# A hybrid decoder block on eight cores: the first chunk of tokens in another order

## The diff under test

It touches chunk 0 alone. Its 28 projection units run in the order FIRST: recurrent units first, the gate units in two groups of four between them; the seven weight blocks are cast and written back in the order FIRST_CASTS, which follows that use. The gate results are copied raw out of PSUM by VectorE (`gcp`), and ScalarE takes their gelu in place, eight in a row. The projection turns through five banks instead of two. The running tile of each recurrent unit lies in the third x buffer, which is loaded later; ScalarE's scaled copy into it becomes a VectorE operation.

```diff
-POS = {**{("gel", j): j for j in range(8)}, **{k: 8 + n for n, k in enumerate(SEQ20)}}
+ORDER = [("gel", j) for j in range(8)] + SEQ20
+
+POS = {u: n for n, u in enumerate(ORDER)}
 POS_KINDS = ("gel", "xr", "gc", "v", "gb")
+FIRST = [("xr", 0), ("gc", 0), ("xr", 1), ("v", 0)] + ORDER[0:4] + [("xr", 2), ("gb", 0)] + ORDER[4:8]
+FIRST += [u for u in SEQ20 if u not in FIRST]
+FIRST_CASTS = (2, 0, 3, 1, 4, 5, 6)
+
+NTH = [{u: n for n, u in enumerate(FIRST)}] + [POS] * (NC - 1)
+
+USED = [1 + max(NTH[0][u] for u in ORDER[4 * b:4 * b + 4]) for b in range(7)]
+
+TURN = [(0, 1, 5, 6, 7)] + [(0, 1)] * (NC - 1)
...
+    if c == 0:
+        out = [("gel0", i) if kind == "gel" else (kind, i) for kind, i in FIRST] + out[out.index(("wo", 0)):]
...
-        gelu_unit(18.0 + 1.8 * k, 0, k)
+        put(56.0 + 0.7 * k, "gelu", 0, k)
     put(9.0, "rsA", 0, 0)
     for n in range(7):
-        put(22.0 + 6.5 * n, "keepM", 0, n)
+        put(22.0 + 6.5 * n, "keepM", 0, FIRST_CASTS[n])
     for k in range(3):
         put(72.0 + 6.5 * k, "keepM", 0, 7 + k)
-    base = 35.0
...
-            if c == 0 and kind == "xr":
-                now += 5.5
+            if c == 0 and kind == "xr" and i >= 3:
+                now = max(now, at["xr", i - 1] + 8.0)
             elif c == 0 and kind == "wo" and i == 0:
-                now = at["xr", 7] + 36.0
+                now = at["xr", 7] + 30.0
...
+        if c == 0:
+            for b in range(7):
+                end = max(at["gel0" if kind == "gel" else kind, i] for kind, i in ORDER[4 * b:4 * b + 4])
+                put(end + 0.05, "ldM", 0, b)
+                if b >= 3:
+                    put(end + 14.0, "keepW", 0, b - 3)
...
+            if kind == "gel0":
+                put(end - COST[kind], "gel", 0, i)
+                put(end + 0.2, "gcp", 0, i)
...
+                    u = max(u, u0 + 7.8)
+                u0 = u
...
+                u = max(u, 54.0 + 1.3 * i)
+                put(u + 9.7, "y", c, i)
+                put(u + 10.3, "sqR", c, i)
...
+        def lru_tiles(c, i):
+
+
+            if c == 0:
+                return X[2][:, i, :], X[2][:, i, :]
+            return acc_t[(8 * c + i) % NACC][:], gl[:, i, :]
+
+        def win_bank(c, n):
+            return banks[TURN[c][n % len(TURN[c])]]
+
...
+                        if c == 2:
+                            e.wait_ge(v_ysR, 8)
...
+                        if n == 0:
                             e.wait_ge(v_hnA, 8 * c + 8)
-                        if pos >= 2:
-                            wait_taken_out(c, pos - 2)
+                        if n >= len(TURN[c]):
+                            wait_taken_out(c, n - len(TURN[c]))
                         elif c > 0:
-                            e.wait_ge(v_wo, 8 * (c - 1) + 7 + pos)
+                            e.wait_ge(v_wo, 8 * (c - 1) + 7 + n)
...
                     elif kind == "gelu":
+                        if c == 0:
+                            e.wait_ge(v_gcp, i + 1)
+                            act(gl[:, i, :], gl[:, i, :], AF.Gelu_apprx_tanh).then_inc(a_gel, 1)
+                            continue
                         e.wait_ge(p_win, 28 * c + i + 1)
-                        if c > 0:
+                        if c == 1:
+                            e.wait_ge(g_y, i + 1)
+                        else:
                             e.wait_ge(v_ysR, 8 * (c - 1) + i + 1)
-                        elif i == 0:
-                            e.wait_ge(v_set, 6)
-                        act(gl[:, i, :], banks[i % 2][:], AF.Gelu_apprx_tanh).then_inc(a_gel, 1)
...
+                        act(xh_t[i % NXH][:, 3:515], win_bank(c, n)[:], AF.Copy).then_inc(a_xh, 1)
+                        if c > 0:
+                            if J >= 8 + NACC:
+                                e.wait_ge(g_y, J - NACC + 1)
+                                e.wait_ge(g_hst, J - NACC + 1)
+                            act(lru_tiles(c, i)[0], win_bank(c, n)[:], AF.Identity, scale=pv[:, PV_RW + 24 + i:PV_RW + 25 + i],
+                                bias=pv[:, PV_RB + i:PV_RB + i + 1]).then_inc(a_tap, 1)
...
+                    elif kind == "gcp":
+                        n = NTH[0]["gel", i]
+                        e.wait_ge(p_win, n + 1)
+                        e.tensor_copy(out=gl[:, i, :], in_=win_bank(0, n)[:]).then_inc(v_gcp, 1)
                     elif kind == "taps":
                         J = 8 * c + i
-                        xh, acc = xh_t[i % NXH], acc_t[J % NACC][:]
-                        e.wait_ge(a_tap, J + 1)
+                        xh, acc = xh_t[i % NXH], lru_tiles(c, i)[0]
+                        if c == 0:
+                            e.wait_ge(a_xh, i + 1)
+                            e.tensor_scalar(out=acc, in0=xh[:, 3:515], scalar1=pv[:, PV_RW + 24 + i:PV_RW + 25 + i],
+                                            scalar2=pv[:, PV_RB + i:PV_RB + i + 1], op0=ALU.mult, op1=ALU.add).then_inc(v_t0, 1)
+                            e.wait_ge(v_t0, i + 1)
+                        else:
+                            e.wait_ge(a_tap, 8 * (c - 1) + i + 1)
...
                     if n >= 7:
-                        e.wait_ge(p_win, 4 * (n - 7) + 4)
+                        e.wait_ge(p_win, USED[n - 7])
                         e.wait_ge(d_cast[n - 7], 16)
...
-                for n in range(7):
+                for n in FIRST_CASTS:
...
-                        e.tensor_tensor(out=gl[:, i, :], in0=acc_t[J % NACC][:], in1=gl[:, i, :], op=ALU.mult).then_inc(g_y, 1)
+                        acc, product = lru_tiles(c, i)
+                        if c == 0:
+                            e.wait_ge(g_hst, i + 1)
+                        e.tensor_tensor(out=product, in0=acc, in1=gl[:, i, :], op=ALU.mult).then_inc(g_y, 1)
```

More of the change, by code:

```diff
@@ L53 @@
 MLP_FREE = [16 * (n // 4) + (4, 8, 16, 16)[n % 4] for n in range(16)]
-COST = {"W": 1.73, "xr": 1.73, "gc": 1.73, "v": 1.73, "gb": 1.73, "gel": 1.73, "wo": 2.6}
+COST = {"W": 1.73, "xr": 1.73, "gc": 1.73, "v": 1.73, "gb": 1.73, "gel": 1.73, "gel0": 1.73, "wo": 2.6}
 def pe_units(c):
@@ L103, in program_order @@
         put(9.5 + 0.8 * k, "hnA", 0, k)
-        gelu_unit(18.0 + 1.8 * k, 0, k)
+        put(56.0 + 0.7 * k, "gelu", 0, k)
     put(9.0, "rsA", 0, 0)
     for n in range(7):
-        put(22.0 + 6.5 * n, "keepM", 0, n)
+        put(22.0 + 6.5 * n, "keepM", 0, FIRST_CASTS[n])
     for k in range(3):
         put(72.0 + 6.5 * k, "keepM", 0, 7 + k)
-    base = 35.0
+    base = 18.0
     for c in range(NC + 1):
@@ L126, in program_order @@
                 pos = POS[kind, i]
-                if pos % 4 == 3:
+                if c > 0 and pos % 4 == 3:
                     put(end + 0.05, "ldM", c, pos // 4)
-                    if c == 0 and pos // 4 >= 3:
-                        put(end + 14.0, "keepW", 0, pos // 4 - 3)
+            if kind == "gel0":
+                put(end - COST[kind], "gel", 0, i)
+                put(end + 0.2, "gcp", 0, i)
             if kind == "W":
@@ L148, in program_order @@
                 gelu_unit(end, c + 1, i)
+            elif kind == "xr" and c == 0:
+                put(end - 1.0, "pre", c, i)
+                put(end + 0.2, "xh", c, i)
+                put(end + 1.2, "his", c, i)
+                put(end + 1.1, "taps", c, i)
+                put(end + 3.6, "xrb", c, i)
+                put(end + 5.6, "bd", c, i)
+                u = end + 8.1
+                if i:
+                    u = max(u, u0 + 7.8)
+                u0 = u
+                put(u + 0.05, "exp1", c, i)
+                put(u + 0.05, "ln1", c, i)
+                put(u + 1.8, "exp2", c, i)
+                put(u + 3.4, "ln2", c, i)
+                put(u + 4.1, "st1", c, i)
+                put(u + 5.6, "exp3", c, i)
+                put(u + 5.4, "st2", c, i)
+                put(u + 9.6, "hst", c, i)
+                u = max(u, 54.0 + 1.3 * i)
+                put(u + 9.7, "y", c, i)
+                put(u + 10.3, "sqR", c, i)
+                put(u + 12.8, "ssR", c, i)
+                if i == 7:
+                    put(u + 12.7, "rsR", c, 0)
+                    for j in range(8):
+                        put(u + 15.1 + 0.8 * j, "ysR", c, j)
+                    for k in range(8):
+                        put(u + 1.2 + 1.7 * k, "sqA", c + 1, k)
+                        put(u + 3.4 + 1.7 * k, "ssA", c + 1, k)
+                    put(u + 17.9, "rsA", c + 1, 0)
             elif kind == "xr":
@@ L213, in program_order @@
                 put(45.0 + m, "ldX", 1, m)
-                put(base + 5.0 + m, "ldX", 2, m)
+                put(base - 24.0 + m, "ldX", 2, m)
             elif c + 2 < NC:
@@ L305, in build @@
         v_cv, v_ct, v_cy, v_ysR, v_ysC = sem("v_cv"), sem("v_ct"), sem("v_cy"), sem("v_ysR"), sem("v_ysC")
+        v_gcp, v_t0 = sem("v_gcp"), sem("v_t0")
         v_wo, v_add, v_fin = sem("v_wo"), sem("v_add"), sem("v_fin")
@@ L398, in _, with wait_taken_out @@
             def _(e):
-                def wait_taken_out(c, pos):
```

(71 more changed lines are left out.)

6 lines of the change are left out of this document (removed).

## The computation

```python
# x: (8, 4096, 1024) float32
h = rmsnorm(x, norm_mix_g[l])
u = jnp.einsum('bsd,dc->bsc', h, w_in[l])
gate_b, gate_c, v, x_r, g = jnp.split(u, split_pts, axis=-1)
y_conv = gate_b * causal_dwconv(gate_c * v, conv_w[l])
xr = causal_dwconv(x_r, rnn_conv_w[l]) + rnn_conv_b[l]
y_rnn = rg_lru(xr, w_a[l], b_a[l], w_x[l], b_x[l], lru_lambda[l])
y_rnn = y_rnn * jax.nn.gelu(g)
y = jnp.concatenate([rmsnorm(y_conv, g_norm_conv[l]),
                     rmsnorm(y_rnn, g_norm_rnn[l])], axis=-1)
x = x + jnp.einsum('bsc,cd->bsd', y, w_out[l])
h = rmsnorm(x, norm_mlp_g[l])
z = jnp.square(jax.nn.relu(jnp.einsum('bsd,df->bsf', h, w_mlp_in[l])))
x = x + jnp.einsum('bsf,fd->bsd', z, w_mlp_out[l])
...
return rmsnorm(x, final_norm_g)
```

## The kernel as it stood

| | before |
|---|---|
| time, median of 3 runs | 1741.71 us (1740.73 to 1741.92) |
| time of the profiled execution | 1740.18 us |
| its span, slowest core | 1738.6 us (cores 1729.9 to 1738.6) |
| TensorE busy | 1578.4 us, 91% |
| VectorE, ScalarE, GpSimd busy | 909.1, 883.5, 465.1 us |
| TensorE busy in the page's first four slices of 40 | 4, 5, 6, 7 tenths |
| DMA busy in the first four slices | 8, 9, 9, 7 tenths |
| mean granted TensorE clock over the span | 0.977 of full speed |

### Its profile

The page is one execution under the profiler, slowest core; times in us unless marked ns, Lnnn a source line. Parts: engine busy times, 40 slices in busy tenths (PEclk is TensorE's granted clock), DMA queues, the critical chain, the costliest instruction groups (busy, mean ns, idle before and its releaser), DMA issues.

```text
span 1738.6 us, 24827 instructions; the slowest of 8 cores (1729.9 to 1738.6 us)
## 1 busy us (share of the span) xinstructions
PE 1578.4 (91%) x7072; PEld 694.4 (40%) x7072; DVE 909.1 (52%) x1158; ACT 883.5 (51%) x1509; POOL 465.1 (27%) x610
## 2 busy tenths in 40 slices
PE   4567999999999998999999999999999999999997
PEld 1222344444434443444434444444434444344443
DVE  1465355636555375644557355563655446573322
ACT  3673566436662466625664356633666246642212
POOL 1220233213331133321332123321333113331321
PEclk9888999999999999999999999999999999999999
DMA  8997579957332463344623364333733345331632
GB/s 190 208 213 227 161 185 228 213 193 242 124 142 99 184 199 131 141 165 147 222 106 138 146 193 171 121 122 129 234 146 146 113 166 182 122 132 63 216 123 97
DMA packets 43331, 281.63 MB, mean 162 GB/s; under 512 B 4928, under 2 KB 4928, under 8 KB 13120
## 3 DMA queue, kind: packets, MB, share of 16 engines
q1 hardware_dynamic: 39456, 252.78, 41.0%
q0 software_dynamic: 3744, 27.26, 9.6%
HBM read 263.25 MB, written 44.04 MB: 177 GB/s over the span
## 4 chain that ended last, share of the span: by engine, by line
PE 46%; ACT 14%; DVE 13%; issue 12%; POOL 7%; DMA 6%; ACTq 1%; DVEq 0%; POOLq 0%; SPq 0%
PE bank L521 15%; PE bank L509 11%; PE bank L488 10%; PE bank L456 8%; ACT s_tr L527 6%; DVE s_acc L664 4%; DVE s_acc L707 4%; POOL s_gl L819 3%; DVE s_ti L703 3%; DMA s_fring<-wf 3%; DMA ws<-s_fring 2%; PE bank L417 2%; POOL s_z L833 2%; ACT s_rt L527 2%; ACT s_xh L527 1%
## 5 line engine op out<-in xcount | busy, mean ns | idle before, releaser
L521 PE MATMUL bank<-s_z,s_fring 128*128 128x512 bf16 x2048 | 481.6, 383 | 39.1 <-POOL s_z L833 33.9
L509 PE MATMUL bank<-s_hTb,s_fring 128*128 128x512 bf16 x2048 | 466.9, 379 | 12.7 <-DVE s_x L758 12.7
L833 POOL TENSOR_TENSOR s_z<-s_rt 128x512 bf16<-128x512 f32 x256 | 298.7, 1170 | 560.6 <-ACT s_rt L527 560.5
L456 PE MATMUL bank<-s_hTa,s_mring 128*128 128x512 bf16 x1664 | 399.1, 385 | 20.5 <-DMA s_mring<-wf 10.7
L521 PEld LDWEIGHTS bank<-s_z,s_fring 128*128 128x128 bf16 x2048 | 200.9, 98 | 293.8 <-issue 65.7
L758 DVE TENSOR_TENSOR s_x<-bank,s_x 128x512 f32<-128x512 f32 x256 | 171.8, 685 | 255.2 <-PE bank L521 255.0
L509 PEld LDWEIGHTS bank<-s_hTb,s_fring 128*128 128x128 bf16 x2048 | 199.2, 98 | 255.5 <-issue 19.2
L527 ACT ACTIVATE s_sq<-s_x 128x512 bf16<-128x512 f32 x192 | 119.3, 627 | 336.9 <-DVE s_x L747 208.6
L456 PEld LDWEIGHTS bank<-s_hTa,s_mring 128*128 128x128 bf16 x1664 | 164.9, 99 | 226.3 <-issue 38.7
L664 DVE SCALAR_TENSOR_TENSOR s_acc<-s_xh,s_pv,s_acc 128x512 f32<-128x512 f32 x192 | 160.9, 838 | 111.8 <-ACT s_acc L527 63.2
L527 ACT ACTIVATE s_rt<-bank 128x512 f32<-128x512 f32 x256 | 150.0, 590 | 122.0 <-PE bank L509 121.2
(11 more groups left out here) (58 smaller groups left out, 1149.8 us busy)
## 6 DMA issues: line engine op xcount, KB each, us to landing
s_fring<-ws SPq DMA_DIRECT2D x112, 1024.0 KB, 6.0
s_mring<-ws SPq DMA_DIRECT2D x70, 1024.0 KB, 6.7
s_fring<-wf POOLq DMA_DIRECT2D x20, 1024.0 KB, 17.0
ws<-s_fring SPq DMA_DIRECT2D x20, 1024.0 KB, 11.7
s_x<-x SPq DMA_DIRECT2D x32, 512.0 KB, 12.7
y<-s_x SPq DMA_DIRECT2D x32, 512.0 KB, 5.8
s_mring<-wf POOLq DMA_DIRECT2D x6, 1024.0 KB, 35.4
ws<-s_mring SPq DMA_DIRECT2D x6, 1024.0 KB, 26.2
```

The source lines that it names most:

```text
L456: mm = e.matmul(banks[pos % 2][:], lhsT=wv[:, k, k0:k0 + 128], rhs=hTa[:, k, :], start=(k == 0), stop=(k == 7))
L509: mm = e.matmul(bank[:], lhsT=wv[:, k, f0:f0 + 128], rhs=hTb[:, k, :], start=(k == 0), stop=(k == 7))
L521: mm = e.matmul(bank[:], lhsT=wv[:, f % 4, j * 128:(j + 1) * 128], rhs=zb[:, f, :], start=(f == 0), stop=(f == 7))
L833: e.tensor_tensor(out=zb[:, i % 8, :], in0=rt[n % NRT][:], in1=rt[n % NRT][:], op=ALU.mult).then_inc(g_z, 1)
```

## Expected

GpSimd's in-order wait for the fifth write-back was taken to bound the opening: two units of 9.8 us after about 110 us, last product near 130 instead of 136.5 us, 6.5 us saved; 1735 us, between 1722 and 1741.

## Timing with the edit

The kernel now needs 0.54% more time.

The changed kernel is slower: 1750.56 us (median; ratio to the kernel before 1.0054, 95% interval 1.0037 to 1.0072), against 1741.71 us. The profiled execution took 1750.56 us, its span 1749.0 us, 10.4 us longer than the 1738.6 us of before.

A forecast was written before the change was run, and what follows sets the result against it.

The forecast's parts named there:

- everything from the first output projection on shifts rigidly: Only the first chunk's mixer changes; all from the first output projection on, at 142.25 us before, moves by the same amount.
- GpSimd is released from the fifth write-back near 105 us: First chunk, GpSimd's in-order wait: released near 105 us again, since the cast and write-back order in time is kept.
- the first unit's early start: First chunk's recurrent units start at about 25 us; if only the start counted, up to 25 us would be saved.
- the place of the seventh unit's history copy behind that wait: On GpSimd, still behind the fifth write-back's wait; three products of 1.28 us go first, seventh unit's taps at about 110 us.
- the 5.8 us from the last product's start to the projection: End of the first chunk's mixer: the tail from last product to output projection stays 5.8 us.
- the units done when GpSimd is released from the fifth write-back: First chunk's recurrent units: six nearly through by about 110 us, where the kernel before had five; two left.
- The sum: First chunk: two units of 9.8 us left, last product near 130 us instead of 136.5 us, 6.5 us saved.
- The strongest way to a slower time: Deferred products, squares and gathered gelu pile up behind GpSimd's release, worked off on the path: 1745 us; slower: 0.08.

## Review

### Why the prediction was wrong

The main cause: the change puts all eight gate products behind weight casts that GpSimd, in order, may issue only when a write-back has landed, and the products' squares (taken for the norm), in ScalarE's order, hold a unit that needs no product. At GpSimd's release from the fifth write-back, 107.55 us, four scans had run, where the kernel before had five at 105.07 us; the last product came at 147.17 instead of 136.49 us. Of these 10.7 us, 2.5 us are the later release and 8.2 us the longer way from it to the last product (39.6 against 31.4 us), about one unit more. With the products back in place behind their scans (and their gelu in two groups of four, from 48.60 and 75.42 us), the rest of the change kept, the kernel took 1740.31 us, ratio to before 1.0006 (0.9996 to 1.0017). With the deferral kept and the casts and MLP write-backs moved out of the way on GpSimd and SyncE, it took 1740.99 us, 1.0008 (0.9987 to 1.0029). Either removes the loss (ratio 1.0054).

Point by point:

- That everything from the first output projection on shifts rigidly held: it began 10.7 us later (152.94 against 142.25 us; 10.1 us in the median of the cores), the profiled span grew by 10.4 us.
- That GpSimd is released from the fifth write-back near 105 us, as before (105.07 us), held: 107.55 us. So did the first unit's early start (first scan 45.52 against 66.49 us), the place of the seventh unit's history copy behind that wait (111.75 us) and the 5.8 us from the last product's start to the projection (152.94 - 147.17 = 5.8).
- The step that failed is that of the units done when GpSimd is released from the fifth write-back: "By then six units are nearly through, where the kernel before had five; two are left". Four were through. The lead of 21 us went in three places. The third and fourth units' history copies came right behind casts at 51.45 and 70.04 us, which waited for write-backs; the lead of the third scan was 8.7 us, of the fourth 4.2 us. The gelu, mixed with exponentials, took six table loads, 7.7 us, and 4.5 us of their own on ScalarE, between 83.67 and 99.42 us. And ScalarE idled 6.78 us, to 109.51 us, for the first product's square, ahead of the exponential for the fifth scan, which ran at 113.80 us, 10.9 us later than before. The last two overlap: with four table loads fewer ScalarE only stood longer and the fifth scan came no earlier (114.75 us), while with the cast for the fifth write-back moved behind the products it came at 106.86 us, 6.9 us earlier.
- The sum then took two units of 9.8 us from about 110 us to the last product. Four units took 147.17 - 107.55 = 39.6 us from the release, 9.9 us each: the pace was right, the number of units was wrong.
- The strongest way to a slower time was named rightly: deferred products and squares piling up behind the release. It was priced at 1745 us, against 1750.56 us, and slower times were given a chance of 0.08. It had not been seen that a square holds units that are not through yet, nor that the casts for the sixth and seventh write-back take over the wait once it is gone (in the changed kernel itself they stood only 1.42 and 0.39 us). With only the fifth one's cast moved the kernel stayed at 1.0059 of before, and with the first five moved at 1.0047: in the latter the sixth one's cast waited 9.76 us and ScalarE stood 10.60 us.
- That more table loads cost the time of the changed kernel is not borne out: with the eight gelu back to back, four loads less, the ratio stayed at 1.0060, and ScalarE stood 13.11 us for the square instead of 6.78 us.
- Nor did the early start pay in any arrangement that was run. With the products in place, with or without the seventh write-back sent earlier, and with all casts behind the products, with or without the MLP write-backs moved, the projection began at 139.1 to 139.7 us in the median of the cores, and at 139.4 us in the kernel before. (With the casts moved alone, the later MLP blocks also landed late, SyncE stood for them, and the kernel took 1753.88 us.) What takes the lead then is seen in part: with all casts behind the products, the chain runs through a weight block that landed only at 51.45 us and through the deferred gelu and table loads on ScalarE, 76.03 to 91.80 us; with the products and the gelu in place, GpSimd still stood 12.03 us for the fifth write-back. No run had the casts out of the way and the gelu in place together, so what the early start is worth without either stays open.

ScalarE's idle stretch is an engine working strictly in order: the Trainium skill, page "Perfetto Trace Analysis", section "Tensor Engine Instruction (MATMUL, LD_WEIGHTS)", says in passing that ScalarE, VectorE and GpSimd are strict FIFO. The trace agrees: 6.78 us idle, while the exponential behind the square had its input from 103.01 us on.

Left open: how the loss divides between the deferral and the gelu's place, since the run that put the products back moved the gelu too; and why one 1 MB write-back takes over 40 us, which no run took apart.

### What to carry to other kernels

Before work is moved ahead, list for each in-order queue what stands behind every DMA wait in it, and follow each such item to the engines that wait for it in order: work deferred "until there is room" can land behind a wait that used to be harmless. Where several waits stand in a row on one queue, removing one hands the gain to the next, so test with all of them gone, and watch what the later transfers then hold up.

### What was not expected of the hardware

Write-backs of the same 1 MB took very different times: the first was issued at 25.29 us and GpSimd was released from it at 41.55 us, the fifth took 45.23 us, and with five casts moved later the sixth was issued at 72.09 us and released GpSimd at 126.64 us. The Trainium skill, page "DMA: Bandwidth & Descriptors", section "Queues, rings and completion order", says that each DMA engine turns between its queues packet by packet; no run here shows that turning. The DMA share was 0.99 to 1.02 from 20 to 50 us as well as 0.99 to 1.04 from 90 to 130 us, so a busy DMA alone does not tell the quick write-back from the slow ones, and no run separated the casts' share from the x loads that stand near them in the same queue.

A table load of ScalarE costs 1.28 us and no more here: one begins at 83.67 us and the gelu behind it at 84.97 us. The Trainium skill, page "ScalarE: Activation LUTs", section "What ACT_TABLE_LOAD costs", adds a drain of 1.38 us to each switch; this trace has no room for it.

TensorE's clock was low after it had idled: behind 15.03 us idle (to 102.98 us) and a broken run of matmuls, the granted clock was 0.50 from 110 to 120 us, the lower of its two levels (1.2 GHz), and 0.67 from 120 to 130 us. Of the 32 projection matmuls from 121.61 us, 9.51 us in all, each took 0.30 us on the mean, where 16 at 62.70 us took 3.62 us, 0.23 us each, at a granted clock of 0.93 (60 to 70 us).
